# Finer interleaving of a two-layer mixer block and reordered attention units in a fused float32 transformer kernel

**Profile.** The page is one execution under the profiler, slowest core; times in us unless marked ns, Lnnn a source line. Parts: engine busy times, 40 slices in busy tenths (PEclk is TensorE's granted clock), DMA queues, the critical chain, the costliest instruction groups (busy, mean ns, idle before and its releaser), DMA issues.

```text
span 2475.5 us, 30968 instructions
## 1 busy us (share of the span) xinstructions
PE 2039.6 (82%) x13426; PEld 1068.5 (43%) x13426; DVE 664.7 (27%) x1539; ACT 412.0 (17%) x967; POOL 21.9 (1%) x42
## 2 busy tenths in 40 slices
PE   6998899898888888877989865667766599889987
PEld 4444554445433333333544431233332266556655
DVE  1030550045112222223342220221001325322532
ACT  2010620002111111001151110100000122222222
POOL 2000000000000000000000000000000000000000
PEclk8999999998999999998999977789898899999999
DMA  9127114721799999994312459999999922132220
GB/s 336 68 73 283 54 35 170 275 99 69 296 409 409 409 408 406 406 407 159 119 52 102 155 215 409 409 406 403 403 403 404 353 102 102 68 136 102 102 77 18
DMA packets 191206, 576.30 MB, mean 233 GB/s; under 512 B 7424, under 2 KB 16080, under 8 KB 191072
## 3 DMA queue, kind: packets, MB, share of 16 engines
q1 hardware_dynamic: 188096, 567.31, 59.6%
q0 software_dynamic: 2512, 6.84, 0.9%
q10 hardware_dynamic: 464, 0.16, 0.0%
HBM read 573.24 MB, written 1.05 MB: 232 GB/s over the span
## 4 chain that ended last, share of the span: by engine, by line
PE 40%; DMA 24%; issue 13%; PEld 10%; DVE 6%; PEldq 3%; ACT 3%; SPq 1%; DVEq 0%
DMA ring<-w_up_e 15%; PE ps L1038 6%; PE ps L667 6%; PEld ps L667 4%; DMA ring<-w_down_e 4%; PE ps L800 3%; PEldq L677 3%; PE ps L956 3%; PEld ps L987 3%; PE ps L757 2%; PE ps L1179 2%; DMA ring<-w_xkv 2%; PE ps L1046 2%; DMA ring<-w_in 1%; PE ps L450 1%
## 5 line engine op out<-in xcount | busy, mean ns | idle before, releaser
L956 PE MATMUL ps<-ring,reg_bc 128*32 128x512 f32 x3072 | 404.3, 664 | 161.6 <-DMA ring<-w_up_e 152.0
L667 PE MATMUL ps<-ring,reg_a 128*128 128x512 f32 (+1 forms) x928 | 393.8, 585 | 12.9 <-DMA ring<-w_in 8.1
L956 PEld LDWEIGHTS ps<-ring,reg_bc 128*32 128x32 f32 x3072 | 94.7, 116 | 446.5 <-DMA ring<-w_up_e 246.4
L667 PEld LDWEIGHTS ps<-ring,reg_a 128*128 128x128 f32 x928 | 176.6, 192 | 227.1 <-issue 215.0
L1975 DVE TENSOR_TENSOR reg_e<-ps,reg_e 128x512 f32<-128x512 f32 x48 | 33.0, 687 | 454.1 <-PE ps L928 454.1
L1038 PE MATMUL ps<-ring,reg_a 128*128 128x512 f32 (+2 forms) x448 | 145.9, 484 | 8.3 <-issue 5.4
L987 PE MATMUL ps<-ring,reg_bc 128*32 128x256 f32 x2048 | 117.1, 380 | 27.4 <-issue 23.2
L2019 DVE COPY reg_a<-ps 32x256 f32<-32x256 f32 x192 | 80.7, 420 | 193.8 <-PE ps L987 191.4
L1442 ACT ACTIVATE reg_bc<-ps 128x512 f32<-128x512 f32 x48 | 28.7, 597 | 609.7 <-PE ps L956 609.7
L1038 PEld LDWEIGHTS ps<-ring,reg_a 128*128 128x128 f32 x448 | 76.1, 194 | 74.2 <-issue 71.0
L987 PEld LDWEIGHTS ps<-ring,reg_bc 128*32 128x32 f32 x2048 | 70.0, 110 | 66.3 <-issue 29.1
(11 more groups left out here) (333 smaller groups left out, 2071.5 us busy)
## 6 DMA issues: line engine op xcount, KB each, us to landing
ring<-w_gate_e SPq DMA_DIRECT2D x128, 1024.0 KB, 12.4
ring<-w_up_e SPq DMA_DIRECT2D x128, 1024.0 KB, 15.2
ring<-w_down_e SPq DMA_DIRECT2D x64, 2048.0 KB, 16.1
ring<-w_in SPq DMA_DIRECT2D x34, 2048.0 KB, 9.2
ring<-w_ada SPq DMA_DIRECT2D x24, 2048.0 KB, 15.4
ring<-w_out SPq DMA_DIRECT2D x8, 2048.0 KB, 9.0
ring<-w_xkv SPq DMA_DIRECT2D x8, 1024.0 KB, 15.8
ring<-w_br_global SPq DMA_DIRECT2D x4, 1024.0 KB, 8.1
```

Source lines behind the costliest of these rows:

```text
L667: mm = pe.matmul(ps[b][:, c0:c1], lhs(t, k), w[:, k, c0:c1], start=(q == 0), stop=(q == len(chunks) - 1))
L956: mm = pe.matmul(ps[s][32 * j:32 * j + 32, :], XGT[:, s, 2 * q + k, e * CAP:(e + 1) * CAP], w[:, j // 2, k, (j % 2) * COL:(j % 2 + 1) * CO ...
```

**Old kernel.**

| what | us |
|---|---|
| median of 3 runs (range) | 2480.64 (2479.21 to 2481.49) |
| the profiled execution, its time; its span | 2477.32; 2475.5 |
| TensorE busy in the span | 2039.6 (82%) |
| VectorE; ScalarE busy | 664.7 (27%); 412.0 (17%) |
| DMA share by stage: 40 to 208; 640 to 1130; 1200 to 1490; 1490 to 1940; 1940 to 2220 us | 0.42; 1.03; 0.37; 1.03; 0.36 |
| chain of waits at the end of the first mixer (520.99 to 531.77) | 10.8 |
| chain of waits at the end of the second mixer (1381.33 to 1389.55) | 8.2 |

**Computes.**

```python
for l in range(DEPTH):                                   # block one
    mod = silu_c @ w_ada[l] + b_ada[l]                   # 1024 -> 6*1024, for latent and context
    sh1, sc1, g1, sh2, sc2, g2 = jnp.split(mod, 6, axis=-1)
    h = modulate(rms_norm(x, norm1_g[l]), sh1, sc1)
    y, yc = mixer_sublayer(...)      # h @ w_in (1536 columns + 3*1024 gate columns), Fourier,
                                     # global and window attention, sigmoid gates, merge, @ w_out
    x = x + g1[:, None, :] * y
    h = modulate(rms_norm(x, norm2_g[l]), sh2, sc2)
    x = x + g2[:, None, :] * expert_choice_ffn(h, ...)   # 16 experts, 12 MB of weights each
...
g = jax.nn.sigmoid(gate_cols).reshape(gate_cols.shape[:-1] + (N_BRANCH, D_MODEL))
m = (g[..., 0, :] * (f_mix @ w_br_fourier) + g[..., 1, :] * (o_g @ w_br_global)
     + g[..., 2, :] * (o_w @ w_br_window))
return m @ w_out
...
# block two, per layer: rms_norm, h @ w_in (4096 columns), three kinds of attention heads
# (block-sparse "moba", differential, stick-breaking), gates, @ w_out, then cross attention
```

**Change tried.** It works on the order in which the same mathematics is done. The modulation slabs stand two between every two large slabs of the first mixer, their rows and columns are copied by ScalarE instead of VectorE, and Fourier steps and head turns stand between matmul groups. Gates and branches keep the weights stationary and let the tokens stream, so the merged result comes out with channels on partitions and needs no turn. The gate rows move into the output projection. The second mixer's norm and turn go tile by tile, begun while the last expert rows are added; the expert gate is multiplied where the expert's output is copied, and not again when rows are added. Block two does its units in the order differential, moba, stick-breaking, with the projection slabs in a matching order; VectorE and ScalarE follow the same order there. The diff is cut to its core.

```diff
+        mixer = [("qkv", s) for s in range(3)] + [("gate", s) for s in range(3)] + [("branch", 0)]
+        mixer += [("gate", 3 + s) for s in range(3)] + [("branch", 1)]
+        for n, (kind, s) in enumerate(mixer):
+            if l == 0 and n:
+                plan += [("ada",) + divmod(ada, 12) for ada in (2 + 2 * n, 3 + 2 * n)]
+            plan.append((kind, l, s))
...
-        plan += [("in2", l, s) for s in (3, 4, 5, 6, 7, 0, 1, 2)]
+        plan += [("in2", l, s) for s in (3, 4, 0, 1, 2, 5, 6, 7)]
...
-UNITS = [("diff", 0), ("diff", 1), ("stick", 0), ("stick", 1), ("stick", 2), ("moba", 0), ("moba", 1), ("moba", 2)]
...
+        def ada_product(n):
+            l, s = divmod(n, 12)
+            i = where[("ada", l, s)]
+            w = slab_view(i)
+            slab_wait(pe, i)
+            pe.wait_ge(*(at(f"ada_row@{l}", s) if s else at("ada_row@0", 12)))
...
+                for j in range(4):
+                    mm = pe.matmul(ps[6][32 * j:32 * j + 32, 0:P], CT[:, k, :],
+                                   w[:, k, j * P:j * P + P], start=(k == 0), stop=(k == KC - 1))
+            mm.then_inc(sem(f"ada_mm@{l}"), 1)
+            last_release(pe)
+        def ada_turn(n):
+            l, s = divmod(n, 12)
+            pe.wait_ge(*at(f"ada_row@{l}", s + 1))
+            pe.wait_ge(*(at(f"ada_done@{l}", s) if s else at("ada_done@0", 12)))
+            pe.transpose(ps[7][:, 0:P], diag[:, (n % 2) * P:(n % 2 + 1) * P], ident[:, :]
+                         ).then_inc(sem(f"ada_turned@{l}"), 1)
...
+        def qkv_group(l, s, t):
+            i = where[("qkv", l, s)]
+            w = slab_view(i)
+            slab_wait(pe, i)
+            pe.wait_ge(*at(f"n1@{l}_ht0", t + 1))
+            pe.wait_ge(*at(f"n1@{l}_ht1", t + 1))
+            c0 = SEQ if l and t >= 2 else 0
+            bank_free(t)
+            for k in range(KC):
+                mm = pe.matmul(ps[t][:, c0:COL], HT[:, k, t * P:t * P + P], w[:, k, c0:COL],
+                               start=(k == 0), stop=(k == KC - 1))
+            group_done(mm, f"qkv@{l}", t)
+        def gate_group(l, b, j, n):
+            i = where[("gate", l, b)]
+            w = slab_view(i)
+            slab_wait(pe, i)
+            bank_free(j)
+            for k in range(KC):
+                mm = pe.matmul(ps[j][:, 0:n], w[:, k, j * P:(j + 1) * P], HT[:, k, 0:n],
+                               start=(k == 0), stop=(k == KC - 1))
+            group_done(mm, f"gate@{l}", j)
+        def branch_groups(l, half, j, tokens):
+            i = where[("branch", l, half)]
+            w = slab_view(i)
+            slab_wait(pe, i)
+            for b, (k0, k1) in enumerate(((0, 2), (2, 6), (6, 8))):
+                n = (half * 4 + j) * 3 + b
+                if half and j * 3 + b < 4:
+                    pe.wait_ge(*at(f"gate@{l}_read{n % 4}", 6))
+                elif n >= 4:
+                    pe.wait_ge(*at(f"merge@{l}", n - 3))
+                for k in range(k0, k1):
+                    mm = pe.matmul(ps[n % 4][:, 0:tokens], w[:, k, j * P:(j + 1) * P], OT[:, k, 0:tokens],
+                                   start=(k == k0), stop=(k == k1 - 1))
+                mm.then_inc(sem(f"br@{l}"), 1)
...
+            tokens = 4 * P if l == 0 else 2 * P
...
+                n1_turn(0, 0)
+            n1_turn(l, 1)
+            qkv_group(l, 0, 0)
+            n1_turn(l, 2)
+            qkv_group(l, 0, 1)
+            n1_turn(l, 3)
+            if l == 0:
+                qkv_group(l, 0, 2)
+                qkv_group(l, 0, 3)
+            last_release(pe)
+            for s in (1, 2):
+                for t in range(4):
+                    qkv_group(l, s, t)
+                    if l == 0:
+                        ada = 2 + 2 * s + t // 2
+                        step = 2 * (s - 1) + t // 2
+                        if t % 2 == 0:
+                            ada_product(ada)
+                            fourier_tokens(0, step)
+                        else:
+                            ada_turn(ada)
+                            fourier_channels(0, step)
+                    elif s == 1 and t % 2 == 0:
+                        fourier_tokens(1, t // 2)
+                    elif s == 1:
+                        fourier_channels(1, t // 2)
+                last_release(pe)
+            for b in range(3):
+                for j in range(4):
+                    gate_group(l, b, j, tokens)
+                    if l == 0:
+                        ada = 8 + 2 * b + j // 2
+                        if j % 2 == 0:
+                            ada_product(ada)
+                        else:
+                            ada_turn(ada)
+                        if b:
+                            turn_heads(0, 4 * (b - 1) + j)
+                    elif b == 2:
+                        turn_heads(1, 2 * j)
+                        turn_heads(1, 2 * j + 1)
+                last_release(pe)
...
+            for j in range(4):
+                pe.wait_ge(*at(f"gate@{l}_read{j}", 3))
+            if l == 0:
+                pe.wait_ge(*at("ada_done@1", 2))
...
+            for j in range(4):
+                branch_groups(l, 0, j, tokens)
+                if l == 0 and j % 2 == 0:
+                    ada_product(14 + j // 2)
+                elif l == 0:
+                    ada_turn(14 + j // 2)
+            last_release(pe)
+            for b in range(3):
+                for j in range(4):
+                    if b == 0:
+                        pe.wait_ge(*at(f"merge@{l}", 9 + j))
+                    gate_group(l, 3 + b, j, tokens)
+                    if l == 0 and j % 2 == 0:
+                        ada_product(16 + 2 * b + j // 2)
+                    elif l == 0:
+                        ada_turn(16 + 2 * b + j // 2)
+                last_release(pe)
+            for j in range(4):
+                branch_groups(l, 1, j, tokens)
+                if l == 0 and j % 2 == 0:
+                    ada_product(22 + j // 2)
+                elif l == 0:
+                    ada_turn(22 + j // 2)
+            last_release(pe)
...
+                    if first:
+                        pe.wait_ge(*at(f"merged@{l}", k + 1))
+                    mm = pe.matmul(ps[b][:, :], MT[:, k, t * P:t * P + P], w[:, k, :], start=(k == 0), stop=(k == KC - 1))
...
                 out_group(0, 2)
+                gate_rows(0, 1)
                 out_group(0, 3)
+                gate_rows(0, 0)
...
-            scatter(E // 4 - 1, range(4 * ns))
+            if l == 0:
+                scatter(E // 4 - 1, range(6))
+                n1_turn(1, 0)
+                scatter(E // 4 - 1, range(6, 8))
+            else:
+                scatter(E // 4 - 1, range(4))
...
+                    for q, k in enumerate((3, 4, 0, 1, 2, 5, 6, 7)):
+                        if k >= 5 and (n, t) == (0, 0):
+                            pe.wait_ge(*at(f"unit_read@{l}", k + 1))
...
+            rows("G00", "in2", 0, 0, HT2)
+            pe.wait_ge(*at(f"rope_diff@{l}", 2))
+            turn_qk("QA", 1152, 1408)
+            scores(0)
+            turn_qk("QB", 1280, 1536)
+            rows("G01", "in2", 0, 1, HT2)
+            last_release(pe)
+            turn(0)
+            scores(1)
+            rows("G10", "in2", 1, 0, HT2)
+            turn(1)
+            values(0)
+            rows("G11", "in2", 1, 1, HT2)
+            last_release(pe)
+            for t in range(2):
+                rows(f"V2{t}", "in2", 2, t, HT2, 0, P)
+            values(1)
+            columns("H0", "in2", 2, 1, HT2)
+            pe.wait_ge(*at(f"rope_moba@{l}", 2))
+            turn_qk("QM0", 0, 384)
+            scores(2)
+            turn_qk("QM1", P, 384 + P)
+            turn_qk("QM2", 2 * P, 384 + 2 * P)
+            columns("H1", "in2", 2, 2, HT2)
+            columns("H2", "in2", 2, 3, HT2)
+            last_release(pe)
+            turn(2)
+            scores(3)
             columns("S0", "in2", 5, 0, HT2)
             columns("S1", "in2", 5, 1, HT2)
+            turn(3)
+            values(2)
+            scores(4)
             columns("S2", "in2", 5, 2, HT2)
             columns("S3", "in2", 5, 3, HT2)
             last_release(pe)
+            turn(4)
+            values(3)
+            scores(5)
+            columns("S4", "in2", 6, 0, HT2)
+            columns("S5", "in2", 6, 1, HT2)
+            rows("V60", "in2", 6, 0, HT2, SEQ, COL)
+            turn(5)
+            values(4)
+            scores(6)
+            rows("V61", "in2", 6, 1, HT2, SEQ, COL)
             last_release(pe)
             for t in range(2):
                 rows(f"V7{t}", "in2", 7, t, HT2, 0, P)
+            columns("H3", "in2", 7, 1, HT2)
+            turn(6)
             values(5)
             scores(7)
...
+            columns("H4", "in2", 7, 2, HT2)
+            columns("H5", "in2", 7, 3, HT2)
+            last_release(pe)
+            turn(7)
             values(6)
...
+        def ada_row(n):
+            l, s = divmod(n, 12)
```

(210 more changed lines are left out.)

508 lines of the change are left out of this document (186 added, 322 removed).

**Outcome.** Faster: a run takes 3.3% less time than it did.

The changed kernel takes 2399.62 us (median of 4 runs, 2396.71 to 2404.35) against 2481.06 us before, a ratio of 0.9674 with a 95% interval of 0.9656 to 0.9691: 81 us faster. The profiled execution has a span of 2396.8 us, 78.7 us less than the one before. TensorE's busy time in it fell by 32.8 us, from 2039.6 to 2006.8, and its idle time by 45.9 us.

The account below looks back on a forecast made before the run. Outside the DMA-paced expert stages the matmul stream was taken to set the time; idle time won back, 35 + 12 + 14 + 8 + 2.5 + 16 = 87.5 us, gave 2393 us, range 2368 to 2428.

Parts of the forecast that it names:

- a possible 15 us more: Whole kernel: fewer drops of the granted clock could add 15 us to the gain, outside the sum.
- First mixer: 35 us of idle time expected: First mixer: three stretches leave TensorE idle for 38.5 us in all; about 35 us of it comes back.
- new short waits: Finer interleaving: new short waits there could take 30 us of the gain.
- Ends of the mixers: 12 us expected: Both mixer ends: the merged tiles' turn and part of the gate rows' wait go, 12 us.
- Second mixer: 14 and 8 us expected: Second mixer: 27 us before the first projection matmul become about 13, winning 14; Fourier and head turns win 8.
- 2.5 us: After the last expert: the additions there give 2.5 us more.
- Block two: 16 us expected: Block two: projections behind each softmax and a later stick-breaking chain win back 16 us over both layers.
- The fear of a slower time: First mixer: 20 modulation slabs each hold TensorE about 9 us behind ScalarE's queue, 180 us, about 2573 us; slower 0.03.

**Why the prediction was right, and which term was off.**

The forecast was 2393 us, with a range of 2368 to 2428, and the kernel takes 2399.6 us. Its account was that the matmul stream sets the time outside the expert stages, that the change moves the same work into gaps, and that the gain, 87.5 us, is idle time won back. The profiled span fell by 78.7 us, of which 45.9 are idle TensorE; the other 32.8 are shorter busy time. About 13 us of busy time are the merged tiles' turns and the gate rows that left the mixers, work that the forecast had named, and 5.4 of these came back as row matmuls in the output projections. The mean granted clock rose from 0.943 to 0.955, which the forecast had left out of its sum as a possible 15 us more; how much of the busy time that is, no run separates. So the direction and the places are right, while the number is nearer than the account, in part by luck: shorter busy time stood in for idle time that did not come back.

**Main cause of the 81 us.** Weight slabs and small stages no longer hold TensorE up as they did. The first mixer is 36.1 us shorter and the second, with its start, 30.2 us; block two gives 14.6 us. What carries the first is the spacing of the modulation slabs: with them in clumps of four again, and everything else as changed, the kernel took 2428.3 us, against 2396.1 with the same products in pairs, 32 us (about 5 of them a longer wait for VectorE's rotary code, which turns the heads by position). The first mixer took 495.0 us before, 483.8 with the clumps and 453.5 with the pairs. Neither the columns that VectorE no longer copies nor the Fourier steps between groups can be that difference, since both kernels have them. Block two and the second mixer's start have runs of their own, told below; the mixers' ends and the second mixer's Fourier steps are read from the traces alone.

**First mixer: 35 us of idle time expected, and the size was wrong.** The step was to take the 38.5 us of idle TensorE in three stretches and to expect nearly all of it back. Without its end (10.4 us, a term of its own) this mixer won 25.7 us. Idle time from its first turn to the output projection, end and attention included, fell only from 45.3 to 26.1 us, which is 19.2 of the 36.1 us. The sums of three windows over this stretch, before and after, show it (length, then the engines' busy time):

```profile
sum 495.00, PE 449.71 PEld 233.89 DVE 131.19 ACT 89.33 POOL 8.35; mean PE 149.90 PEld 77.96 DVE 43.73 ACT 29.78 POOL 2.78
```

```profile
sum 458.90, PE 432.84 PEld 222.44 DVE 111.20 ACT 108.30 POOL 8.51; mean PE 144.28 PEld 74.15 DVE 37.07 ACT 36.10 POOL 2.84
```

The other 16.9 us are shorter busy time. 8.0 of them are the merged turn and the gate rows, 4.0 us each, which left the stretch; what the other 8.9 are is open. The large matmuls behind attention ran at a granted clock of 1.00 instead of 0.97, 596 ns each in the mean against 611 and 607, but over the whole stretch the large matmuls' rows add up to no less than before (312.9 against 311.4 us). The idle time that stayed is, in its largest piece, one new wait of 9.9 us: the first head turn was put behind the first group of the second gate slab, while the rotary code that it needs starts only after ScalarE is through the first slab's sigmoids and the heads' root. With all head turns in the third gate slab the kernel took 2387.8 us (ratio 0.9615, interval 0.9595 to 0.9634) and reached the output projection 13.4 us earlier. The prediction allowed for "new short waits" of up to 30 us without looking for one; ScalarE's program would have shown it, which takes that root right behind the first gate slab both before and after the change.

**Ends of the mixers: 12 us expected, 13 measured.** The chains of 10.8 and 8.2 us between the last branch and the output projection are 0.4 and 0.3 us now, and 3.6 and 1.8 us of row matmuls came back behind output groups.

**Second mixer: 14 and 8 us expected, 15.7 and 5.5 measured.** The first term is the start, the second Fourier steps and head turns. They exchange 1.7 us, since two tile turns that stood in front of the projections now stand between them; their sum, 21.2 us, is close to the 22 expected. With all four tiles normalised and turned before the first projection group again, the start takes 7.7 us more, with a copy and an addition for each expert row again in place of one operation, 5.4 us more. After the last expert the halved additions were to give 2.5 us and gave 2.2; the two-step additions cost 2.0 there.

**Block two: 16 us expected, 14.6 measured.** The forecast took the 9.2 us of idle time in a stretch of the first layer for both; the matching stretch of the second had 7.6. With block two in its old order the changed kernel took 2422.6 us, 18 us more by the ratios, at a clock of 0.94 and 0.95 in the two layers against 0.96 and 0.97.

**The fear of a slower time did not come true.** In that case each of the 20 interleaved modulation slabs was to hold TensorE for 9 us behind ScalarE's queue. Even with both products of a pair back to back and nothing between them, each wait for ScalarE's copy took 0.4 us, and that kernel (2396.1 us) was not slower.

The Trainium skill, on the page "TensorE: Matmul & The Clock Gate", section "Loop structure matters more than you think", advises matmuls that stay back to back while DMA overlaps them. This case agrees: the clumped and the paired kernel load the same slabs, and the clumps have 43.6 us of idle TensorE in the first mixer, the pairs 24.2.

**What to carry to other kernels.**

Where big and small weight slabs share a ring, space the small ones so that their landings fit under the big products; a clump of four small products, 1.9 us each here, used up slabs faster than they landed, and that cost up to 27 us in one mixer, lost clock included. When a stage is moved earlier into a matmul stream, follow each input of it through the other engines' in-order programs: its place must lie behind the slowest of them, not only behind the matmuls. Of the idle time read from busy shares not all comes back: look for the new waits by name before the sum is believed.

**What the runs showed of the hardware.**

One wait cost more than its length. Over the 9.9 us in which TensorE stood idle at the first head turn, and over the matmuls behind it, the granted clock fell:

```profile
190.40:200.30 9.90, 0.00 (x0) 0.00 (x0) 9.41 (x21) 0.28 (x1) 0.00 (x0) 0.71 0.60 212
200.30:206.00 5.70, 5.66 (x11) 2.95 (x12) 0.00 (x0) 2.37 (x4) 0.00 (x0) 0.60 0.01 3
```

These are windows of the changed kernel, the clock third from the right. Its chain in the same place:

```profile
201.43 8.64 PE ps L731 x16
210.62 6.87 PE ps L731 x16
```

At a mean of 0.60 the engine ran mostly at the lower of its two levels, 1.2 GHz, and the gate group behind the wait took 8.64 us where the next took 6.87: 1.8 us on top of the 9.9. The Trainium skill, on the page "TensorE: Matmul & The Clock Gate", section "Part 1: The HAM clock gate", says that the default state is throttled and that activity releases it; this trace agrees, with 0.71 and 0.60 in and behind the idle time and a group back at 6.87 us after it.

Halving the columns cost nothing. In the second mixer the gates' matmuls stream 256 tokens against stationary weights, with twice as many weight loads; a slab takes 14.05 us, against 13.97 us with 512 columns before. Its 64 recorded loads of 190 ns in the mean, 12.1 us in all, lie under the matmuls. The Trainium skill says on the same page, in "Part 3: Packing small matmuls — row/col tiling", that weight loads overlap with matmuls in flight only when the row group differs, and a little above it that a load into the background weight buffer is pulled ahead as well. Here all loads fill the whole array and overlapped all the same, so against the first statement the measurement decides; which buffer they went to no run shows.
